# w_in in plain fp32 instead of three split products

## The chip, the cores and the metric

One core of one Trainium2 chip runs the whole layer. The metric is the device time of one execution in microseconds (us). The engines have short names in profiles: PE is TensorE (matrix products, into PSUM), DVE is VectorE, ACT is ScalarE, POOL is GpSimd, SP is the engine that issues nearly all transfers. PEld is PE's loading of the stationary operand. Each engine runs its own instructions in program order and waits on semaphores for the others.

## The reference

A decoder layer for 256 tokens of width 2048, all in float32:

```python
h = rms_norm(x, norm1_w[l])
z = h @ w_in[l]                       # 2048 x 8192
u, q, k, v = z[..., :1024], z[..., 1024:2048], z[..., 2048:3072], z[..., 3072:4096]
g_ssm, g_attn = sigmoid(z[..., 4096:6144]), sigmoid(z[..., 6144:])
y_ssm  = s5_branch(u, ...)            # diagonal state space, 64 groups, then a GLU
y_attn = diff_attention(q, k, v, ...) # 8 heads, two softmaxes each
merged = g_ssm * (y_ssm @ w_proj_ssm[l]) + g_attn * (y_attn @ w_proj_attn[l])
x = x + merged @ w_out[l]
h2 = rms_norm(x, norm2_w[l])
x = x + hierarchical_moe(h2, ...)     # 32 experts, top group of 4, top 2 of its 8
return rms_norm(x, final_norm_w)
```

The change concerns the second line alone. The matrix w_in is 64 MB; the expert weights that follow are 384 MB.

## The kernel before

**The stages.** The program has three parts in time. In the first, w_in is multiplied, and the state-space branch and the attention are computed between its pieces. In the second, the five dense products (the GLU, the two projections, w_out) run. In the third, a loop over items, each 32 slots of one expert, gathers tokens, multiplies them with that expert's three matrices and adds the result back.

**The product with w_in.** x is transposed by PE, two of sixteen 128-row blocks to a PSUM bank, and multiplied by norm1_w on its way to SBUF (L765). w_in comes in 128 pieces of 256 rows by 512 columns, 512 KB each, through a ring in SBUF (L348): piece p lies in place p % RAW, and is loaded as soon as piece p - RAW has been consumed (semaphore piece_used). 4 pieces are a chunk, 8 a block of 512 columns of z; there are 32 chunks (`w_in_chunk`, L1378). For a block, PE adds sixteen products into one bank for each half of the tokens; ACT takes it to SBUF with the row scale of the norm (`block_out`, L539).

**The split.** PE multiplies operands of the type fp32r here, to which float32 values are cast. x and w_in are each split into such a high part and the difference: ACT casts to fp32r (`high_w`, L482, for w_in; L487 for x), POOL subtracts for w_in (`low_w`, L712), DVE for x (`low_hT`, L761), and PE adds x_hi w_hi, x_hi w_lo and x_lo w_hi into the same bank. The low part of w_in overwrites its raw piece; the high part has a ring of its own of HIS places.

**What runs between the chunks.** PE's order is written out by hand: after chunk 0 the transposes of the state-space parameters (L1350, L1357); after chunk 5 those of u (L1394); after chunks 5 to 8 a quarter of stage A each (L1407, L1414, L1424: powers of the state matrix against u); after chunks 15 to 18 a quarter of stage C each (L1444, L1447: the output of the scan); after chunk 19 the transposes of q and k, and from chunk 20 on six rounds of softmax (L1477, L1488, L1500). All of these wait for DVE, which computes the parameters (L784 to L850), four quarters for stage A (`start_quarter`, `raise_`, L858 to L882, then semaphore bp_ok, L906), the scan over 32 time steps (L935 to L941), the operands of stage C (L945, L949, the rotation of q and k at L961 to L966, four quarters more up to L977), and the softmax (L990 to L1009). A quarter of DVE's work waits for PE to have used the one before.

**POOL** also copies u into place (L721) and clears a tile (L724), between the low parts of pieces 23 and 24 and of pieces 27 and 28.

**SP** issues x, the first RAW pieces, some small loads of parameters, and then each next piece; other small loads stand at fixed pieces (`p == RAW + 3`, `p == 4 * PPC + RAW + 1` and others), so they follow the same number of consumed pieces whatever RAW is. After the last piece it loads the dense matrices into the same ring, and later the experts'.

Of the kernel before, what the change touches and what calls it, by code (L numbers as in the profile page):

```python
# [5 lines left out]
F32 = mybir.dt.float32  # L6
# [3 lines left out]
ALU = mybir.AluOpType  # L10
ACT = mybir.ActivationFunctionType
# [3 lines left out]
P = 128  # L15
D = 2048
T = 256
TT = T // P
KT = D // P
W = 1024  # L20
WK = W // P
BLK = 512
# [6 lines left out]
PK = 2  # L29
PF = PK * BLK  # L30
RAW, HIS = 6, 4
# [47 lines left out]
def hybrid_block(nc, a, out):  # L79
    ctx = ExitStack()  # L80
    with ctx:
# [108 lines left out]
        def raw_piece(p):  # L190
            r = p % RAW
            o_ = (r if r < 4 else r + HIS) * PF
            return slice(o_, o_ + PF)

        def hi_piece(p):
            o_ = (4 + p % HIS) * PF
            return slice(o_, o_ + PF)

        def low_h(n):

            if n < 4:
                return bcw_r[:, n * BLK:(n + 1) * BLK], bcw[:, n * BLK:(n + 1) * BLK]
            o_ = HTL + (n - 4) * BLK
            return ring_r[:, o_:o_ + BLK], ring[:, o_:o_ + BLK]

        hT_lo = [low_h(kt // 2)[0][:, (kt % 2) * T:(kt % 2 + 1) * T] for kt in range(KT)]
# [24 lines left out]
        def raw_half(hc):  # L231
# [52 lines left out]
            "sum_ps sig_ok swr_ok swt_ps swt_sb gcol_ok ag_ok at_ps at_ok dn_ps dn_hi dn_lo piece_used whi_ok wlo_ok hx_ok hl_ok d_in "  # L284
# [184 lines left out]
        def _(act):  # L469
# [5 lines left out]
            def high_w(p):  # L475

                if p >= N_PIECE:
                    return
                act.wait_ge(w_full[p % RAW], 16 * (p // RAW + 1))
                if p >= HIS:  # L480
                    act.wait_ge(S["piece_used"], p - HIS + 1)
                act.activation(ring_r[:, hi_piece(p)], ring[:, raw_piece(p)], ACT.Copy).then_inc(S["whi_ok"], 1)  # L482


            for n in range(8):
                act.wait_ge(S["v_free"], n + 1)
                act.activation(ht_r[:, n * BLK:(n + 1) * BLK], low_h(n)[1], ACT.Copy).then_inc(S["hx_ok"], 1)  # L487
                if n < HIS:
                    high_w(n)

# [108 lines left out]
            for c in range(N_WIN):  # L599
# [96 lines left out]
        def _(pool):  # L696
# [12 lines left out]
            def low_w(p):  # L709

                pool.wait_ge(S["whi_ok"], p + 1)
                pool.tensor_tensor(ring_r[:, raw_piece(p)], ring[:, raw_piece(p)], ring_r[:, hi_piece(p)].bitcast(F32),  # L712
                                   ALU.subtract).then_inc(S["wlo_ok"], 1)

            for p in range(N_PIECE):
                low_w(p)
                if p == PPC * (PE_A[0] + 1) - 1:
                    pool.wait_ge(S["uj_in"], 16 * 8)
                    pool.wait_ge(S["v_free"], 8)
                    pool.wait_ge(S["ss_done"], 2)  # L720
                    pool.tensor_copy(up, yp.rearrange("p i (g m) -> p g i m", g=16)).then_inc(S["up_ok"], 1)  # L721
                if p == PPC * (PE_A[0] + 2) - 1:
                    pool.wait_ge(S["ut_ok"], 1)
                    pool.memset(xa[:, 2048:4096], 0.0).then_inc(S["tq_zero"], 1)  # L724
# [20 lines left out]
        def _(v):  # L745
# [12 lines left out]
            def low_hT(n):  # L758
                lo_, f = low_h(n)
                v.wait_ge(S["hx_ok"], n + 1)  # L760
                v.tensor_tensor(lo_, f, ht_r[:, n * BLK:(n + 1) * BLK].bitcast(F32), ALU.subtract).then_inc(S["hl_ok"], 1)  # L761
# [555 lines left out]
        def _(pe):  # L1317
# [42 lines left out]
            def w_in_chunk(k):  # L1360
# [5 lines left out]
                for p in range(PPC * k, PPC * (k + 1)):  # L1366
                    if b == 0:
                        pe.wait_ge(S["hl_ok"], p + 1)
                    pe.wait_ge(S["wlo_ok"], p + 1)
                    w_hi = ring_r[:, hi_piece(p)].rearrange("p (k n) -> p k n", k=PK)  # L1370
                    w_lo = ring_r[:, raw_piece(p)].rearrange("p (k n) -> p k n", k=PK)
                    for kk in range(PK):
                        kt = PK * (p % (2 * PPC)) + kk
                        for t in range(TT):
                            x_hi = ht_r[:, kt * T + t * P:kt * T + (t + 1) * P]
                            x_lo = hT_lo[kt][:, t * P:(t + 1) * P]
# [383 lines left out]
```

## Time and profile before

| | us |
|---|---|
| median of 3 runs | 1879.05 |
| lowest and highest | 1871.33, 1882.45 |
| the profiled execution | 1878.32 |
| its span, first to last instruction | 1876.6 |
| PE, DVE, ACT, POOL busy in the span | 1438.1, 1003.1, 540.7, 356.7 |
| mean granted share of TensorE's clock | 0.907 |

The profile is of one execution. Its page gives busy shares, forty equal slices of the span, the chain of work that ended last, and groups of equal instructions; further views give single instructions in order of time, who waited for whom, and sums by stretch. A plain fp32 product of PE appears as two records, an fp32r product as one. A record's duration overlaps the next one's, so the pace of PE is read from where records start.

### The profile page before, as it was taken

To read this page: it belongs to the slowest core of one execution; us is meant where nothing else is said; L and a number is where in the kernel's file an instruction comes from. 1 tells how busy PE (TensorE), PEld (TensorE's weight loads), DVE (VectorE), ACT (ScalarE), POOL (GpSimd) and SP (SyncE) were. 2 spreads that over 40 slices of the span, in tenths; PEclk is the share of its full clock that TensorE was granted. 3 is DMA by queue.
4 is the path that set the end of the run, shared out by engine and by line. 5 is a ranking of instruction groups with operands and counts; after the bars stand their busy time and mean duration, and the time that the engine had idled before them with its cause. 6 is when DMAs were issued, how large, how long until landed. Compare 5 with 4: busy or idle time off the path is not lost.

```text
span 1876.6 us, 23609 instructions
## 1 busy us (share of the span) xinstructions
PE 1438.1 (77%) x8518; PEld 828.6 (44%) x8519; DVE 1003.1 (53%) x1682; ACT 540.7 (29%) x752; POOL 356.7 (19%) x162
## 2 busy tenths in 40 slices
PE   5977898067999899897777777767777877777775
PEld 4766786056778677676222222222222222222221
DVE  4966489873566565454454443535345444353444
ACT  4422133023564343332222121222222212222222
POOL 5833268044578500010000000000000000000000
PEclk9967689588999999899998988989899998998998
DMA  6722145034445455456899999999996999999996
GB/s 183 191 77 78 45 159 179 0 115 125 135 146 177 159 170 198 170 185 264 336 418 418 417 418 417 419 417 419 416 418 278 418 417 419 417 420 416 418 417 247
DMA packets 144651, 522.58 MB, mean 278 GB/s; under 512 B 21856, under 2 KB 26400, under 8 KB 111200
## 3 DMA queue, kind: packets, MB, share of 16 engines
q1 hardware_dynamic: 142448, 520.40, 71.9%
q0 software_dynamic: 400, 1.32, 0.2%
q8 instruction: 29, 0.48, 0.1%
q10 hardware_dynamic: 1760, 0.28, 0.1%
q14 instruction: 14, 0.11, 0.0%
HBM read 515.41 MB, written 2.10 MB: 276 GB/s over the span
## 4 chain that ended last, share of the span: by engine, by line
DMA 36%; PE 32%; DVE 19%; issue 5%; ACT 3%; POOL 2%; SPq 1%; ACTq 1%; DVEq 0%; PEldq 0%
DMA r<-in_expert_w_up 36%; PE pb L1532 10%; PE pb L1679 6%; PE pb L1378 4%; POOL ring_r L712 2%; PE pb L1713 2%; PE pb L1424 2%; DVE r L858 1%; DVE r L861 1%; PE pb L1414 1%; PE pb L1646 1%; DVE xa L863 1%; DVE xa L860 1%; PE pb L1727 1%; SPq L439 1%
## 5 line engine op out<-in xcount | busy, mean ns | idle before, releaser
L712 POOL TENSOR_TENSOR ring_r<-ring,ring_r 128x1024 fp32r<-128x1024 f32 x128 | 333.0, 2616 | 286.9 <-ACT ring_r L482 286.2
L1378 PE MATMUL pb<-ring_r,ht_r 128*128 128x512 f32 x1024 | 327.2, 401 | 14.2 <-POOL ring_r L712 9.2
L1378 PEld LDWEIGHTS pb<-ring_r,ht_r 128*128 128x128 f32 x1024 | 195.5, 194 | 62.7 <-POOL ring_r L712 12.3
L482 ACT ACTIVATE ring_r<-ring 128x1024 fp32r<-128x1024 f32 x128 | 134.9, 1058 | 255.8 <-PE pb L1378 209.0
L1290 DVE TENSOR_TENSOR xa<-xa,pb 128x512 f32<-128x512 f32 x264 | 169.4, 682 | 10.5 <-PE pb L1728 10.3
L1727 PE MATMUL pb<-z_r,ht_r 128*128 128x512 f32 x264 | 126.5, 479 | 43.4 <-PE pb L1713 21.8
L1283 DVE TENSOR_TENSOR ypk_r<-pb,z_r 128x512 fp32r<-128x512 f32 x132 | 91.4, 692 | 124.2 <-ACT z_r L686 124.2
L686 ACT ACTIVATE z_r<-pb 128x512 fp32r<-128x512 f32 x132 | 78.9, 598 | 246.4 <-PE pb L1713 246.4
L1679 PE MATMUL pb<-r,ht 128*32 128x512 f32 x528 | 84.5, 771 | 74.6 <-DMA r<-in_expert_w_up 74.6
L1679 PE MATMUL pb<-ring,ht 128*32 128x512 f32 x1056 | 126.3, 595 | 10.9 <-DMA ring<-in_expert_w_up 10.9
L1271 DVE COPY z<-pb 128x512 f32<-128x512 f32 x33 | 22.8, 692 | 203.6 <-PEq L1683 203.6
L1727 PEld LDWEIGHTS pb<-z_r,ht_r 128*128 128x128 f32 x264 | 52.3, 198 | 176.3 <-DVE xa L1290 109.8
L1532 PE MATMUL pb<-r_r,z_r 128*128 128x512 f32 x288 | 112.9, 392 | 0.0
L1728 PE MATMUL pb<-ypk_r,ht_r 128*128 128x512 f32 x264 | 106.8, 405 | 0.0
L680 ACT ACTIVATE z<-pb 128x512 f32<-128x512 f32 x33 | 19.7, 597 | 296.7 <-PE pb L1646 296.7
L1378 PE MATMUL pb<-ring_r,bcw_r 128*128 128x512 f32 x256 | 103.2, 403 | 0.0
L589 ACT ACTIVATE r_r<-ring 128x2048 fp32r<-128x2048 f32 x35 | 66.7, 1915 | 121.2 <-DMA ring<-in_w_out 44.9
L1378 PE MATMUL pb<-ring_r 128*128 128x512 f32 x256 | 101.1, 395 | 0.0
L1713 PE MATMUL pb<-r,z 128*32 128x512 f32 x528 | 87.1, 790 | 15.3 <-DVE z L1279 15.3
L1045 DVE TENSOR_TENSOR ring_r<-ring,r_r 128x2048 fp32r<-128x2048 f32 x35 | 79.9, 2311 | 30.9 <-ACT r_r L589 30.7
L1646 PE MATMUL pb<-z,ht 128*32 128x512 f32 x544 | 72.4, 653 | 14.8 <-PE pb L1679 10.2
L1679 PE MATMUL pb<-s,ht 128*32 128x512 f32 x528 | 63.5, 598 | 25.1 <-issue 25.1
(320 smaller groups left out, 2096.7 us busy)
## 6 DMA issues: line engine op xcount, KB each, us to landing
ring<-in_w_in SPq DMA_DIRECT2D x128, 512.0 KB, 3.8
s<-in_expert_w_gate SPq DMA_DIRECT2D x32, 2048.0 KB, 21.6
ring<-in_expert_w_gate SPq DMA_DIRECT2D x32, 2048.0 KB, 23.5
ring<-in_expert_w_up SPq DMA_DIRECT2D x32, 2048.0 KB, 25.7
r<-in_expert_w_up SPq DMA_DIRECT2D x32, 2048.0 KB, 26.8
r<-in_expert_w_down SPq DMA_DIRECT2D x32, 2048.0 KB, 23.3
ring<-in_expert_w_down SPq DMA_DIRECT2D x32, 2048.0 KB, 22.8
ring<-in_w_out SPq DMA_DIRECT2D x8, 2048.0 KB, 7.7
```

The lines of the kernel that those rows point to most:

```text
L482: act.activation(ring_r[:, hi_piece(p)], ring[:, raw_piece(p)], ACT.Copy).then_inc(S["whi_ok"], 1)
L712: pool.tensor_tensor(ring_r[:, raw_piece(p)], ring[:, raw_piece(p)], ring_r[:, hi_piece(p)].bitcast(F32), ALU.subtract).then_inc(S["wlo_ok ...
L1045: v.tensor_tensor(raw_half(hc)[1], raw_half(hc)[0], r45_r[:, hi_slot(hc)].bitcast(F32), ALU.subtract).then_inc(S["lo_ok"], 1)
L1283: v.tensor_tensor(ys_lo[:, n], pb[5 + n % 2][:], ys_hi[:, n].bitcast(F32), ALU.subtract).then_inc(S["dn_lo"], 1)
L1290: v.tensor_tensor(xs, xs, pb[(7, 1)[m % 2]][:], ALU.add).then_inc(S["sc_free"], 1)
L1378: ins = pe.matmul(pb[b0 + t][:], x_, w_[:, kk, :], start=(kt == 0 and j == 0), stop=(kt == KT - 1 and j == 2))
L1532: ins = pe.matmul(pb[b0 + t][:], x_, w_[:, kk, :], start=(first and kk == 0 and j == 0), stop=(last and kk == HK - 1 and j == 2))
L1646: ins = pe.matmul(pb[0][32 * n:32 * n + 32, :], sel[:, t], h2b[n][:, t].rearrange("p j d -> p (j d)"), start=(t == 0), stop=(t == TT - 1))
L1679: ins = pe.matmul(pb[2 + part][32 * g_:32 * g_ + 32, :], xT[:, kt % 4, kt // 4, :], wv[:, kk, :], start=(kt < 4), stop=(kt >= KT - 4))
L1713: ins = pe.matmul(pb[5 + n % 2][32 * k:32 * k + 32, :], aTe[:, k, :], wv[:, k, (n % 2) * BLK:(n % 2 + 1) * BLK], start=True, stop=True)
L1727: pe.matmul(bank, swt[:, t * P:(t + 1) * P], ys_hi[:, n], start=True, stop=False)
L1728: pe.matmul(bank, swt[:, t * P:(t + 1) * P], ys_lo[:, n], start=False, stop=True).then_inc(S["sc_ps"], 1)
```

## The change

x is kept whole after its transposes, and so is each piece of w_in; PE multiplies the two in plain fp32, one product in place of three. The casts of ACT, the subtractions of POOL and DVE, their four semaphores, and the ring of high parts are gone. The ring holds ten raw pieces, all of them in flight at first, in place of six raw and four high ones.

```diff
-RAW, HIS = 6, 4
+RAW = 10
...
         def raw_piece(p):
-            r = p % RAW
-            o_ = (r if r < 4 else r + HIS) * PF
+            o_ = (p % RAW) * PF
             return slice(o_, o_ + PF)
...
@@ ACT
-            def high_w(p):
...
-                act.activation(ring_r[:, hi_piece(p)], ring[:, raw_piece(p)], ACT.Copy).then_inc(S["whi_ok"], 1)
-            for n in range(8):
-                act.wait_ge(S["v_free"], n + 1)
-                act.activation(ht_r[:, n * BLK:(n + 1) * BLK], low_h(n)[1], ACT.Copy).then_inc(S["hx_ok"], 1)
-                if n < HIS:
-                    high_w(n)
...
-                high_w(PPC * (c + 1))
                 if 0 <= r < 6:
                     exps(r)
-                for p in range(1, PPC):
-                    high_w(PPC * (c + 1) + p)
@@ POOL
-            def low_w(p):
...
-            for p in range(N_PIECE):
-                low_w(p)
-                if p == PPC * (PE_A[0] + 1) - 1:
-                    pool.wait_ge(S["uj_in"], 16 * 8)
...
-                if p == PPC * (PE_A[0] + 2) - 1:
-                    pool.wait_ge(S["ut_ok"], 1)
...
+            pool.wait_ge(S["uj_in"], 16 * 8)
+            pool.wait_ge(S["v_free"], 8)
+            pool.wait_ge(S["ss_done"], 2)
+            pool.tensor_copy(up, yp.rearrange("p i (g m) -> p g i m", g=16)).then_inc(S["up_ok"], 1)
+            pool.wait_ge(S["ut_ok"], 1)
+            pool.memset(xa[:, 2048:4096], 0.0).then_inc(S["tq_zero"], 1)
@@ DVE
             for n in range(8):
                 bank = v_bank()
-                v.tensor_tensor(low_h(n)[1].rearrange("p (k t) -> p k t", k=2), bank[:].rearrange("p (k t) -> p k t", k=2),
+                v.tensor_tensor(hT[:, 2 * n:2 * n + 2], bank[:].rearrange("p (k t) -> p k t", k=2),
                                 bc(w1c[:, 2 * n:2 * n + 2], 2, T), ALU.mult).then_inc(S["v_free"], 1)
-                if n:
-                    low_hT(n - 1)
-            low_hT(7)
@@ PE
                     if b == 0:
-                        pe.wait_ge(S["hl_ok"], p + 1)
-                    pe.wait_ge(S["wlo_ok"], p + 1)
...
+                        pe.wait_ge(S["v_free"], p + 1)
+                    pe.wait_ge(w_full[p % RAW], 16 * (p // RAW + 1))
...
-                            for j, (x_, w_) in enumerate(((x_hi, w_hi), (x_hi, w_lo), (x_lo, w_hi))):
-                                ins = pe.matmul(pb[b0 + t][:], x_, w_[:, kk, :], start=(kt == 0 and j == 0),
-                                                stop=(kt == KT - 1 and j == 2))
+                            ins = pe.matmul(pb[b0 + t][:], hT[:, kt, t * P:(t + 1) * P], wv[:, kk, :], start=(kt == 0),
+                                            stop=(kt == KT - 1))
```

On PE, before, the transposes of x are followed by chunk 0 and the transposes of the parameters; ht_r and bcw_r hold the high and low parts of x, ring_r those of w_in.

```order
L1341 MATMUL pb<-ident,xa 128x128 x32
L1378 MATMUL pb<-ring_r,ht_r 128x512 x2
L1378 MATMUL pb<-ring_r,bcw_r 128x512
...
L1350 MATMUL pb<-ident,ypk 128x32 x3
L1357 MATMUL pb<-ident,ypk 128x128 x8
```

The same place in the change, and on to the first quarter of stage A:

```order
L1291 MATMUL pb<-ident,xa 128x128 x32
L1324 MATMUL pb<-ring,ht 128x512 x16
L1300 MATMUL pb<-ident,ypk 128x32 x3
L1307 MATMUL pb<-ident,ypk 128x128 x8
L1324 MATMUL pb<-ring,ht 128x512 x80
L1340 MATMUL pb<-ident,xa 128x128 x16
L1353 MATMUL pb<-ident,xa 128x128 x16
L1360 MATMUL pb<-r,xa 128x32 x16
L1370 MATMUL pb<-r 128x64 x16
```

The places of the stages between the chunks stay; a chunk is 16 products where it was 48.

On POOL, before, the copy of u (xa<-ypk) and the clearing of its tile stand between the low parts of w_in (ring_r).

```order
L707 MEMSET st 128x64
L712 TENSOR_TENSOR ring_r<-ring,ring_r 128x1024 x24
L721 COPY xa<-ypk 128x2048
L712 TENSOR_TENSOR ring_r<-ring,ring_r 128x1024 x4
L724 MEMSET xa 128x2048
L712 TENSOR_TENSOR ring_r<-ring,ring_r 128x1024 x100
L727 MEMSET wp 128x256
```

In the change the same two stand directly behind the first clearings.

```order
L674 MEMSET r 128x2048
L675 MEMSET st 128x64
L680 COPY xa<-ypk 128x2048
L682 MEMSET xa 128x2048
L685 MEMSET wp 128x256
```

All 128 subtractions are gone, and nothing else of POOL's changed its order.

## Rows read from the trace of the kernel before

**Rows 1.** The page, forty slices: POOL's busy tenths, and GB/s.

```profile
POOL 5833268044578500010000000000000000000000
...
GB/s 183 191 77 78 45 159 179 0 115 125 135 146 177 159 170 198 170 185 264 336 418 418 417 418 417 419 417 419 416 418 278 418 417 419 417 420 416 418 417 247
```

**Rows 2.** The chain that ended last: start us, us, engine and line.

```profile
573.72 10.91 PE pb L1378 x48
...
634.53 3.03 PE pb L1378 x12
...
877.87 3.51 PE pb L1612 x32
```

**Rows 3.** Stretches: us, busy PE, PEld, DVE, ACT, POOL, clock, DMA, GB/s.

```profile
132.00:242.00 110.00, 88.86 (x384) 78.60 (x384) 61.88 (x87) 21.05 (x26) 30.63 (x12) 0.70 0.18 58
...
323.00:373.00 50.00, 0.00 (x0) 0.00 (x0) 44.82 (x113) 1.63 (x3) 2.57 (x2) 0.54 0.03 11
```

**Rows 4.** Waits of PE up to 640 us: total us, times, longest.

```profile
PE pb L1444 <- DVEq L977: 72.5, 4, 51.1
PE pb L1407 <- DVEq L906: 28.1, 4, 8.5
...
PE pb L1378 <- POOL ring_r L712: 9.2, 7, 3.1
...
PE pb L1488 <- DVEq L1009: 5.9, 5, 2.6
```

**Rows 5.** Timeline of DVE, parameters and first quarter: start us, us, what.

```profile
40.19 0.26 DVE L780 COPY par<-pb 128x96 f32<-128x96 f32 x1 [3.67 <-PE pb L1350]
...
52.17 0.19 DVE L820 TENSOR_TENSOR par<-par 128x32 f32<-128x32 f32 x1
...
52.78 2.39 DVE L822 TENSOR_TENSOR par<-par 128x32 f32<-128x32 f32 x1
...
112.74 0.69 DVE L863 TENSOR_TENSOR xa<-r 128x512 f32<-128x512 f32 x1
```

**Rows 6.** The page's groups: busy us, mean ns, idle before and releaser.

```profile
L712 POOL TENSOR_TENSOR ring_r<-ring,ring_r 128x1024 fp32r<-128x1024 f32 x128 | 333.0, 2616 | 286.9 <-ACT ring_r L482 286.2
...
L1290 DVE TENSOR_TENSOR xa<-xa,pb 128x512 f32<-128x512 f32 x264 | 169.4, 682 | 10.5 <-PE pb L1728 10.3
```

**Rows 7.** Timeline of DVE, 326 to 382 us: scan steps, then stage C.

```profile
332.08 0.22 DVE L935 TENSOR_TENSOR r<-st,par 128x64 f32<-128x64 f32 x1
...
333.19 0.23 DVE L935 TENSOR_TENSOR r<-st,par 128x64 f32<-128x64 f32 x1
...
339.79 3.47 DVE L945 MEMSET r<- 128x4096 f32 x1 [1.09 <-issue]
...
363.03 0.29 DVE L875 TENSOR_TENSOR r<-sml,par 128x128 f32<-128x128 f32 x1 [0.16 <-DVE z L966]
...
372.34 0.69 DVE L863 TENSOR_TENSOR xa<-r 128x512 f32<-128x512 f32 x1
```

**Rows 8.** Timeline of PE in the expert stage, plain fp32.

```profile
925.30 1.92 PE L1679 MATMUL pb<-s,ht 128*32 128x512 f32 x16 [0.73 <-issue]
927.03 1.91 PE L1679 MATMUL pb<-ring,ht 128*32 128x512 f32 x16
```

**Rows 9.** Timeline of PE, transposes of x and the first w_in records.

```profile
13.54 1.97 PE L1341 MATMUL pb<-ident,xa 128*128 128x128 f32 x8 [1.63 <-DVE bcw L765]
...
26.44 1.11 PE L1341 MATMUL pb<-ident,xa 128*128 128x128 f32 x4 [1.64 <-DVE ring L765]
27.21 1.20 PE L1378 MATMUL pb<-ring_r,ht_r 128*128 128x512 f32 x2
```

**Rows 10.** Timeline of PE, stage A: the first quarter, then the fourth.

```profile
117.12 6.88 PE L1414 MATMUL pb<-r,xa 128*128 128x32 f32 x32
...
230.40 4.11 PE L1414 MATMUL pb<-r,xa 128*128 128x32 f32 x32
234.81 7.06 PE L1424 MATMUL pb<-r 128*128 128x64 f32 x32 [0.30 <-PE pb L1414]
```

More of the change, by code:

```diff
@@ L190, in raw_piece @@
         def raw_piece(p):
-            r = p % RAW
-            o_ = (r if r < 4 else r + HIS) * PF
+            o_ = (p % RAW) * PF
             return slice(o_, o_ + PF)
[L195 to L206, printed above, removed]
         d_b = sml[:, 0:W]
@@ L283, in hybrid_block @@
             "iota_ok acc_ok tabc_ok tab_ps fw_in sel_ok xg_ps xg_sb xt_ps xt_sb gate_ps gate_sb up_ps up_sb "
-            "sum_ps sig_ok swr_ok swt_ps swt_sb gcol_ok ag_ok at_ps at_ok dn_ps dn_hi dn_lo piece_used whi_ok wlo_ok hx_ok hl_ok d_in "
+            "sum_ps sig_ok swr_ok swt_ps swt_sb gcol_ok ag_ok at_ps at_ok dn_ps dn_hi dn_lo piece_used d_in "
             "gb_in hi_ok lo_ok half_used alo_ok si_ok istep sc_ps sc_free item_chunk moe_ok fss_done "
@@ L474, in _ @@
             load_c(act, 1, "ssm_c_im")
-            def high_w(p):
[L477 to L481, printed above, removed]
-                act.activation(ring_r[:, hi_piece(p)], ring[:, raw_piece(p)], ACT.Copy).then_inc(S["whi_ok"], 1)
-            for n in range(8):
-                act.wait_ge(S["v_free"], n + 1)
-                act.activation(ht_r[:, n * BLK:(n + 1) * BLK], low_h(n)[1], ACT.Copy).then_inc(S["hx_ok"], 1)
-                if n < HIS:
-                    high_w(n)
             act.wait_ge(S["x_in"], 32)
@@ L707, in _ @@
             pool.memset(st_j[:, 0], 0.0).then_inc(S["st0_ok"], 1)
-            def low_w(p):
-                pool.wait_ge(S["whi_ok"], p + 1)
-                pool.tensor_tensor(ring_r[:, raw_piece(p)], ring[:, raw_piece(p)], ring_r[:, hi_piece(p)].bitcast(F32),
-                                   ALU.subtract).then_inc(S["wlo_ok"], 1)
-            for p in range(N_PIECE):
-                low_w(p)
-                if p == PPC * (PE_A[0] + 1) - 1:
-                    pool.wait_ge(S["uj_in"], 16 * 8)
-                    pool.wait_ge(S["v_free"], 8)
-                    pool.wait_ge(S["ss_done"], 2)
-                    pool.tensor_copy(up, yp.rearrange("p i (g m) -> p g i m", g=16)).then_inc(S["up_ok"], 1)
-                if p == PPC * (PE_A[0] + 2) - 1:
-                    pool.wait_ge(S["ut_ok"], 1)
-                    pool.memset(xa[:, 2048:4096], 0.0).then_inc(S["tq_zero"], 1)
+            pool.wait_ge(S["uj_in"], 16 * 8)
[4 more added lines that the diff above has]
+            pool.memset(xa[:, 2048:4096], 0.0).then_inc(S["tq_zero"], 1)
             pool.wait_ge(S["y2_ok"], 1)
@@ L756, in _ @@
             v.wait_ge(S["norms_in"], 32)
[L758 to L761, printed above, removed]
             for n in range(8):
                 bank = v_bank()
-                v.tensor_tensor(low_h(n)[1].rearrange("p (k t) -> p k t", k=2), bank[:].rearrange("p (k t) -> p k t", k=2),
+                v.tensor_tensor(hT[:, 2 * n:2 * n + 2], bank[:].rearrange("p (k t) -> p k t", k=2),
                                 bc(w1c[:, 2 * n:2 * n + 2], 2, T), ALU.mult).then_inc(S["v_free"], 1)
-                if n:
-                    low_hT(n - 1)
-            low_hT(7)
             v.wait_ge(S["ss_done"], 2)
@@ L1367, in w_in_chunk @@
                     if b == 0:
-                        pe.wait_ge(S["hl_ok"], p + 1)
-                    pe.wait_ge(S["wlo_ok"], p + 1)
-                    w_hi = ring_r[:, hi_piece(p)].rearrange("p (k n) -> p k n", k=PK)
-                    w_lo = ring_r[:, raw_piece(p)].rearrange("p (k n) -> p k n", k=PK)
+                        pe.wait_ge(S["v_free"], p + 1)
+                    pe.wait_ge(w_full[p % RAW], 16 * (p // RAW + 1))
+                    wv = ring[:, raw_piece(p)].rearrange("p (k n) -> p k n", k=PK)
                     for kk in range(PK):
@@ L1374, in w_in_chunk @@
                         for t in range(TT):
-                            x_hi = ht_r[:, kt * T + t * P:kt * T + (t + 1) * P]
-                            x_lo = hT_lo[kt][:, t * P:(t + 1) * P]
-                            for j, (x_, w_) in enumerate(((x_hi, w_hi), (x_hi, w_lo), (x_lo, w_hi))):
-                                ins = pe.matmul(pb[b0 + t][:], x_, w_[:, kk, :], start=(kt == 0 and j == 0),
-                                                stop=(kt == KT - 1 and j == 2))
+                            ins = pe.matmul(pb[b0 + t][:], hT[:, kt, t * P:(t + 1) * P], wv[:, kk, :], start=(kt == 0),
+                                            stop=(kt == KT - 1))
                             if kt == KT - 1:
```

## The prediction

> **What bounds the kernel now.** I read the busy slices first, to split the span [rows 1]: each is 47 us long, GpSimd (POOL) works in the first fourteen, to about 640 us, and the DMA moves no more than 191 GB/s in any of these; from the twenty-first on it stands at 416 to 420 but for one slice and the last. The change touches only the first part, the product with w_in. Its last piece is multiplied at 634.53 + 3.03 = 637.6 us by the chain of waits [rows 2]. The 1876.6 - 637.6 = 1239 us behind it start from there and keep their code; a gain or loss of the first part arrives at the end whole.
>
> Next the table of stretches [rows 3]. From 323 to 373 us TensorE (PE) does nothing at all, while VectorE (DVE) is busy for 45 of these 50 us; from 132 to 242 PE is busy for 89 of 110. The table of waits says for whom PE waits [rows 4]: 72.5 us for the DVE work ahead of stage C (once 51.1, three times 7.1), 28.1 us for that ahead of stage A (once 8.5, three times 6.5), 9.2 us for the low parts from POOL, 5.9 us for the softmax.
>
> Why is DVE slow? In its timeline two equal instructions stand side by side [rows 5]: a 128x32 product at L820 takes 0.19 us, the next like it, at L822, 2.39 us, and seven more up to L829 take as long as that. One low part at POOL lasts 2.6 us [rows 6], and DVE instructions that read and write SBUF wait out its length. Between 326 and 372 us, where POOL stands still, none of them is slow: a scan step takes 1.11 us, a quarter of stage C 10 us [rows 7].
>
> **The change, part by part.** All durations come from the profiled execution, 1878.3 us with a span of 1876.6; the median of the three timed runs, 1879.05, is 0.04% above it.
>
> *PE's own work.* A product of 128x512 is three fp32r records now; 48 of them, a chunk of 16 products, take 10.91 us [rows 2], 0.227 each and 0.68 a product. 512 products (32 chunks of 4 pieces, each with 2 row blocks of w_in and 2 halves of the tokens) make 349 us. A plain fp32 product of 512 columns stands in the expert stage: two records each, four products side by side in column groups. 16 records there, four rounds, take 927.03 - 925.30 = 1.73 us [rows 8]: 0.433 a round, 0.866 a product. There the weights have 32 columns, here 128. Bounds: below, 0.86 (the first round of a run is the slow one); above, the load of 128 weight columns in the open: 32 records of a 36-column product, which are little but loads, take 3.51 us [rows 2], 0.11 each, so 0.866 + 0.22 = 1.09. I take 0.866, because the fp32r records load 128 columns each and still follow one another every 0.227 us, so most of a load is hidden in half the time. Price: 512 x (0.866 - 0.680) = **+95 us**; a chunk goes from 11.3 us, with what lies between two of them, to 14.3.
>
> *The first matmul.* PE's transposes of x are paced by DVE, which multiplies a bank and then subtracts beside POOL; PE idles 1.6 us ahead of the last bank, as of most, and the first w_in record starts at 27.21 [rows 9]. The subtraction goes, with the ScalarE (ACT) cast ahead of it. The second pair of banks starts at 13.54 and takes 1.97 us; six banks at this pace end at 19.5, and there the first w_in record can start: **-7.7**. Bounds: nothing, if the first pieces are late, and -9. A piece is 0.5 MB, 1.3 us at the 418 GB/s of rows 1, and has been on its way since the start.
>
> *The removed waits of PE.* The 9.2 us for POOL go, since PE now waits for the DMA alone: a piece is wanted every 3.5 us, 150 GB/s. For each wait on DVE the longer PE chunk is set against the shorter DVE chain:
> - Stage A, first: the DVE chain runs from 40.19 to 113.4 [rows 5]. It starts at about 37, after chunk 0, and loses at least the 17 us of those eight products (8 x 2.2), so it is ready by 93. PE gets there at 19.5 + 6 x 14.3 + 3 (parameters, low clock at the start) + 5 (the turn of u), about 113. Cover 20 us.
> - Stage A, three more, and stage C, three: a quarter takes 10 us undisturbed [rows 7], at stage A with 1 us of copies ahead. PE has a chunk of 14.3 us in that time. Cover 3 us; if it is gone, 3 us come back at each of the six.
> - Scan to stage C: 32 steps x 1.11 = 36 us, then 339.79 to 373.0, 33 us undisturbed [rows 7], 70 us with the start. PE has seven chunks, 100 us. Cover 30 us; the wait of 51.1 us goes.
> - Softmax: five waits of up to 2.6 us; the longer chunk alone, 3.0 us, covers each, with nothing gained on DVE.
>
> Together **-115.7 us** (72.5 + 28.1 + 9.2 + 5.9). Bounds: -116, and -63 if DVE stays as slow as it is (rival 1).
>
> *TensorE's clock.* From 132 to 242 us, stage A, the granted clock is 0.70 on the mean [rows 3]: most of it lies at the lower level, 1.2 GHz, after PE's idle time ahead of each quarter. The same 32 small products take 6.88 us in the first quarter and 4.11 in the fourth [rows 10]. Without the idle time I count on half of that difference in three quarters: **-4**. Bounds 0 and -31 (rival 3).
>
> *Moved at no cost.* SP issues ten pieces ahead of the small loads instead of six; PE wants the first of these after chunk 0, 15 us behind its first w_in record, and the delay of four issues shows only if it is longer than that. Later loads hang on the same counts of consumed pieces as before (18 for u, 37 for the Toeplitz tiles). POOL's copy of u stood between low parts and now follows its DMA alone; chunk 5 hides it, and were it late by all of its DMA, the 5 us of the turn of u would come twice. ACT loses 136 casts, and no other work of ACT is later for it.
>
> Sum: 95 - 7.7 - 115.7 - 4 = -32, so 1878.3 - 32 = **1846 us**. What is late next is PE itself: from 20 to about 605 us it would hardly wait.
>
> The page "SBUF — State Buffer" of the Trainium skill (section "Who interferes with whom") says that only the port pair shared by DVE and GpSimd causes contention among engines, and that it is held for a whole instruction. By that rule the stalls go with POOL's subtractions, and rival 1 gets nothing; the trace agrees as far as the 2.39 us of rows 5 stand beside the 2.6 of rows 6.
>
> **Rivals.**
> 1. *DVE stays slow* (slower). While POOL stands still from 326 us, PE, ACT and the w_in loads stand still too, so one of them could be what holds DVE up. Then only the longer chunks shorten the waits, by 3.0 us each: 10.6 us remain at stage A's three (19.6 - 9), 30 at the scan (51.1 - 21), 12.4 at stage C's three (21.4 - 9), 53 together: 1899 us. It decides against the change from three fifths of these 53 us on. Against it: in the expert stage, with PE and the DMA at work, a DVE addition of 512 columns takes 0.68 us [rows 6], though it reads one operand from PSUM; and the slow instructions have POOL's length.
> 2. *Every pass pays what an fp32r record pays.* Four passes of 0.227 us make 0.907 us a product: 512 x 0.227 = 116 instead of 95, so 1867 us. For it: the weights have 128 columns, as in those records. Against it: rows 8, where a product takes 0.866.
>  The page "FP8 and Floating Point Precision" of the Trainium skill (section "TensorE Precision Notes") gives true fp32 four passes through the array. Taken with the three records of before, a product grows by a third by it, which is this rival.
> 3. *The clock stays high in stage A.* All four quarters then take 4.1 us for each of two groups of small products instead of about 7 (23 us), and four chunks lose the slow start of 2 us (8 us): 27 us more than I count, 1819 us. For it: no idle time is left there. Against: in the fourth quarter the second group still takes 7.06 us, just after the first took 4.11 [rows 10].
> 4. *The weight loads come into the open*: 1024 x 0.11 = 113 us, 1959 us. The fp32r chunk of rows 2 speaks against it.
>
> **How the numbers follow.** Forecast 1846 (its own range 1830 to 1862): 0.64. Rival 1: 0.08. Rival 2: 0.09. Rival 3: 0.12. Rival 4: 0.03. The rest, 0.04, is spread evenly. A measurement of this kernel can tell about 0.5%, 9.4 us, from no change. Faster by more than that (below 1869.6): forecast, rival 3 and most of rival 2, 0.85. Slower: rivals 1 and 4 but for a part, 0.09. Within: 0.06. The range takes in rivals 2 and 3: 1814 to 1870.
>
> **What would show it.** Right: w_in records 0.43 us apart; the first at 19 to 21 us; no PE wait over 3 us for DVE between 20 and 600 us; the scan over in about 40 us; the 128x32 products of the parameters all at 0.2 us; w_in ending near 605 us; 1239 us behind it. Wrong: DVE instructions of over 2 us with POOL silent (rival 1), records 0.45 (rival 2) or 0.54 us apart (rival 4). A time outside the range with w_in ending near 605 would mean that the stretch behind it doesn't simply move.

## The result: 1811.3 us, and where the gain came from

The changed kernel takes 1811.31 us (median of four runs, 1809.1 to 1811.9), the kernel before 1877.53 us beside it: a ratio of 0.9647, with an interval of 0.9616 to 0.9678. That is 66 us of gain where the prediction has 32, and 2.7 us below the range's lower end. The profiled span is 1809.9 us, 66.7 below the one of before.

POOL is all but silent, and the granted clock (PEclk, tenths of full speed, forty slices) stays up. First the clock's row of the page before, then two rows of the page after:

```profile
PEclk9967689588999999899998988989899998998998
```

```profile
POOL 1000000000000000100000000000000000000000
PEclk9988899999999999998999889989989998999898
```

The last long piece of the chain of waits that belongs to w_in (start us, us, engine and line; the answer to [rows 2]) ends at 540.36 + 27.72 = 568.1 us:

```profile
540.36 27.72 PE pb L1324 x64
```

Before, w_in ended at 637.6. So 69.5 us were gained in the stretch that the change touches, and the 1241.8 us behind it are 2.8 longer than before; nothing was gained there.

PE's waits up to 572 us (total us, times, longest; the answer to [rows 4]):

```profile
PE pb L1291 <- DVE ht L718: 2.2, 2, 1.8
...
PE pb L1353 <- ACT r L475: 1.5, 5, 0.3
```

The four waits of the prediction are gone: 72.5, 28.1, 9.2 and 5.9 us. What is left on DVE up to the end of w_in are 2.2 us in the transposes of x, ahead of the first product.

PE's start, in its timeline (start us, us, line, tiles; the answer to [rows 9]): the last bank of x, then the first chunk of w_in. The first record starts at 18.63, 8.6 us earlier than before.

```profile
17.48 1.31 PE L1291 MATMUL pb<-ident,xa 128*128 128x128 f32 x8 [0.34 <-DVE ht L718]
18.63 13.90 PE L1324 MATMUL pb<-ring,ht 128*128 128x512 f32 x32
```

From the first start to the last of these 32 records lie 13.31 us, 0.429 each: a product costs 2 x 0.429 = 0.859 us.

DVE's scan, which POOL's low parts slowed before, runs without a stall (two starts of a step and its last instruction; the answer to [rows 7]). A step takes 1.13 us with PE, ACT and the w_in loads all at work:

```profile
209.81 0.23 DVE L885 TENSOR_TENSOR r<-st,par 128x64 f32<-128x64 f32 x1 [0.25 <-DVE st L867]
...
210.94 0.22 DVE L885 TENSOR_TENSOR r<-st,par 128x64 f32<-128x64 f32 x1
...
246.28 0.19 DVE L891 TENSOR_TENSOR st<-st,r 128x32 f32 x1
```

What the prediction did not count stands in PE's groups by shape. First the kernel before, up to 638 us (line, operation, tiles, count | busy us, mean ns | idle before and its releaser): stage A's small products, stage C's, and the transposes ahead of stage A.

```profile
L1424 PE MATMUL pb<-r 128*128 128x64 f32 x128 | 28.2, 422 | 1.2 <-PE pb L1414 1.2
L1414 PE MATMUL pb<-r,xa 128*128 128x32 f32 x128 | 24.7, 370 | 0.0
L1447 PE MATMUL pb<-xa,r 128*32 128x128 f32 x256 | 16.6, 399 | 0.0
L1407 PE MATMUL pb<-ident,xa 128*128 128x128 f32 x64 | 15.2, 427 | 28.1 <-DVEq L906 28.1
L1444 PE MATMUL pb<-xa,r 128*32 128x128 f32 x128 | 10.8, 420 | 72.5 <-DVEq L977 72.5
```

The same groups of the kernel after, up to 572 us:

```profile
L1370 PE MATMUL pb<-r 128*128 128x64 f32 x128 | 27.1, 409 | 1.2 <-PE pb L1360 1.2
L1360 PE MATMUL pb<-r,xa 128*128 128x32 f32 x128 | 14.8, 275 | 0.0
L1393 PE MATMUL pb<-xa,r 128*32 128x128 f32 x256 | 10.1, 273 | 0.0
L1353 PE MATMUL pb<-ident,xa 128*128 128x128 f32 x64 | 8.8, 280 | 1.8 <-ACT r L475 1.5 <-PE pb L1324 0.3
...
L1390 PE MATMUL pb<-xa,r 128*32 128x128 f32 x128 | 6.7, 275 | 0.8 <-PE pb L1324 0.8
```

These are the same instructions in the same counts, and four of the five groups now stand near 275 ns instead of 370 to 427. The reason shows in the first quarter of stage C, in the timeline of the kernel before (its first eight products, the second eight and sixteen, and the last sixteen):

```profile
373.34 0.65 PE L1444 MATMUL pb<-xa,r 128*32 128x128 f32 x8 [51.11 <-DVEq L977]
...
374.59 0.68 PE L1444 MATMUL pb<-xa,r 128*32 128x128 f32 x8
375.02 1.11 PE L1447 MATMUL pb<-xa,r 128*32 128x128 f32 x16
...
377.58 0.89 PE L1447 MATMUL pb<-xa,r 128*32 128x128 f32 x16
```

and of the kernel after:

```profile
308.90 0.43 PE L1390 MATMUL pb<-xa,r 128*32 128x128 f32 x8
309.12 0.65 PE L1393 MATMUL pb<-xa,r 128*32 128x128 f32 x16
```

The windows of the two quarters (us; busy PE, PEld, DVE, ACT, POOL; clock; DMA share; GB/s), before and after, show a granted clock of 0.53 and of 1.00:

```profile
373.30:378.40 5.10, 5.06 (x96) 4.89 (x96) 0.00 (x0) 0.00 (x0) 0.00 (x0) 0.53 0.01 3
```

```profile
308.20:311.10 2.90, 2.83 (x96) 2.59 (x96) 0.00 (x0) 0.36 (x1) 0.00 (x0) 1.00 0.54 186
```

The wait ahead of these products was charged a second time, as products that run at the lower level of the clock (1.2 of 2.4 GHz); that the wait is the reason, two of the runs below show. Only L1370 keeps its price.

Added up from one start of a PE record to the next, over the w_in stretch, the terms are these; the first column is the prediction's:

| Term | forecast, us | measured, us |
|---|---|---|
| 512 products of w_in | +95 | +91.6 (512 x (0.859 - 0.680)) |
| first w_in record | -7.7 | -8.6 |
| waits for DVE and POOL | -115.7 | -115.7 |
| PE at the lower clock level | -4 | -30 |
| waits of PE for ACT (2.6 at L1394, 1.8 at L1465) | none | -3.6 |
| not assigned | none | -3 |
| sum, up to the end of w_in | -32 | -69.5 |

The -30 are: L1414 -9.9, stage C's four quarters -9.1 (5.1 to 2.83 us each), L1407 -5.1, L1424 -1.2, the q and k turns -1.1, and -3.7 for w_in records that ran at half speed (15.2 us above the usual pitch before, 11.4 after). L1407's -5.1 has 1.5 us of new waits for ACT in it (L1353 in the table of waits), so PE's waits for ACT fell by 2 us on balance.

### The profile page after: what moved, and what is told of

Its sections match the earlier page's. It is cut to its first block, busy times and chain, and to the rows that moved or that the text cites. A ratio compares the mean times of both kernels' runs of the same rounds, so it can differ in the third digit from the quotient of the medians.

```text
span 1809.9 us, 22189 instructions
## 1 busy us (share of the span) xinstructions
PE 1494.6 (83%) x8006; PEld 702.0 (39%) x8007; DVE 783.1 (43%) x1674; ACT 405.9 (22%) x616; POOL 23.9 (1%) x34
## 4 chain that ended last, share of the span: by engine, by line
PE 54%; DMA 37%; DVE 3%; ACT 2%; issue 2%; SPq 2%; DVEq 0%; ACTq 0%
DMA r<-in_expert_w_up 36%; PE pb L1324 25%; PE pb L1478 11%; PE pb L1625 7%; PE pb L1659 2%; SPq L426 2%; PE pb L1370 1%; PE pb L1592 1%; PE pb L1673 1%; PE pb L1360 1%; PE pb L1674 1%; DMA par<-in_norm_w 1%; ACT L650 1%; PE pb L1463 1%; ACT z_r L654 1%
## 5 line engine op out<-in xcount | busy, mean ns | idle before, releaser
L1324 PE MATMUL pb<-ring,ht 128*128 128x512 f32 x1024 | 452.8, 602 | 5.0 <-PE pb L1324 1.9
L1324 PEld LDWEIGHTS pb<-ring,ht 128*128 128x128 f32 x1024 | 195.6, 193 | 250.2 <-issue 243.5
L510 ACT ACTIVATE z<-pb,par 128x512 f32<-128x512 f32 x24 | 16.5, 687 | 258.0 <-PE pb L1324 257.9
L1659 PE MATMUL pb<-ring,z 128*32 128x512 f32 x528 | 70.3, 605 | 0.0
L1625 PEld LDWEIGHTS pb<-r,ht 128*32 128x32 f32 x528 | 16.5, 125 | 129.3 <-DMA r<-in_expert_w_up 98.9
L1223 DVE TENSOR_TENSOR z<-z,pb 128x128 f32<-128x128 f32 x33 | 9.5, 288 | 129.3 <-ACT z L650 129.3
```

Of the source, the lines that this page charges most:

```text
L1324: ins = pe.matmul(pb[b0 + t][:], hT[:, kt, t * P:(t + 1) * P], wv[:, kk, :], start=(kt == 0), stop=(kt == KT - 1))
L1625: ins = pe.matmul(pb[2 + part][32 * g_:32 * g_ + 32, :], xT[:, kt % 4, kt // 4, :], wv[:, kk, :], start=(kt < 4), stop=(kt >= KT - 4))
L1659: ins = pe.matmul(pb[5 + n % 2][32 * k:32 * k + 32, :], aTe[:, k, :], wv[:, k, (n % 2) * BLK:(n % 2 + 1) * BLK], start=True, stop=True)
```

## The experiments

Two questions were open. Was it POOL that slowed DVE, and by what? And is it the clock that doubled the gain, or did something else in the old chunks cost time? Theory P: POOL's subtraction reads SBUF and holds DVE up for the length of its one instruction. Theory C: a wait of PE also costs clock, in the small products behind it. Rivals: the ACT casts or the ring's depth did it, and the clock only follows. The kernel before ran again beside each group of experiments, with medians from 1874.8 to 1880.3 us, so a difference of some 5 us from the kernel after is not clear of noise.

### Putting POOL's work back, reading or only writing

To the kernel after, an instruction of POOL per piece was added whose result nobody uses. In the first run it reads SBUF, in the second it only writes:

```diff
+                    if k == 2:
+                        sp.wait_ge(S["wlo_ok"], N_PIECE)
...
+            def low_w(p):
...
+                if p >= 4:
+                    pool.wait_ge(S["piece_used"], p - 3)
+                pool.tensor_tensor(ring[:, 10240:11264], ht[:, 0:1024], ht[:, 0:1024], ALU.subtract).then_inc(S["wlo_ok"], 1)   # first run
+                pool.memset(ring[:, 10240:12288], 0.0).then_inc(S["wlo_ok"], 1)   # second run
...
```

SP's third dense load waits for the last of them. The time behind w_in is no longer for it: 1239.1 and 1241.3 us.

> The changed kernel, with 128 subtractions given back to POOL: same shape (128x1024), one for each piece of w_in, paced by the pieces that PE has consumed. They read x in SBUF and write a place that nobody reads, and PE never waits for them. Theory P (POOL's subtractions held DVE up): single DVE instructions of 2.2 to 2.9 us come back, PE waits again for stage A, the scan and stage C, less than before by 2.7 us for each chunk in between: about 11 + 32 + 13 us and some clock with them, so 1865 to 1890 us against 1811. Rival (DVE was held up by the ACT casts, the products or the loads of before): 1811 within 5 us, and DVE's small products stay at 0.2 us.

> The changed kernel, with 128 POOL instructions that only write SBUF (clearings of 128x2048, about 1.8 us each), paced like those of the run before this one. Theory P in its narrow form (the lock is between two readers): 1811 within 5 us, and DVE stays fast. Its wide form (any POOL work on SBUF holds DVE up): three quarters of the loss of the reading run, 1850 to 1870 us.

The reading form takes 1830.8 us (0.9737, 0.9712 to 0.9762, against the kernel before), 19.5 more than the kernel after; the writing form 1808.0 (0.9614, 0.9589 to 0.964), no more. POOL is busy in both (line, operation, tiles, count | busy us, mean ns | idle and releasers), reading:

```profile
L684 POOL TENSOR_TENSOR ring<-ht 128x1024 f32<-128x1024 f32 x128 | 259.4, 2027 | 301.0 <-PE pb L1338 274.2 <-PEq L1346 21.1 <-DVE ht L732 5.0
```

and only writing:

```profile
L684 POOL MEMSET ring<- 128x2048 f32 x128 | 232.0, 1813 | 308.5 <-PE pb L1338 278.1 <-PEq L1346 25.1 <-DVE ht L732 5.0
```

With the reading form the slow DVE instructions are back, as in [rows 5], in DVE's timeline (start us, us, line):

```profile
45.07 0.19 DVE L786 TENSOR_TENSOR par<-par 128x32 f32<-128x32 f32 x1
45.18 1.92 DVE L787 TENSOR_TENSOR par<-par 128x32 f32<-128x32 f32 x1
```

and PE's largest wait on DVE with them (total us, times, longest):

```profile
PE pb L1404 <- DVEq L941: 18.4, 4, 15.4
```

A stall is about as long as one POOL instruction (1.9 of 2.03 us). So theory P stands for the form that reads; the two forms differ in their operation too, a subtraction and a clearing. The size was missed: 1865 at least was expected. Between two POOL instructions, 3.4 us apart, DVE is free for 1.5 us here; in the kernel before for 0.3 us. DVE's stalls add up to some 87 us here and to some 141 before.

The page "SBUF — State Buffer" of the Trainium skill (section "Who interferes with whom") says that a DVE instruction with two inputs in SBUF contends with a GpSimd instruction that reads SBUF and not with one that only writes it. The two runs agree, 19.5 us against none.

### Putting ACT's casts back, alone and with POOL

```diff
+            def high_w(p):
...
+                act.activation(ring_r[:, 11264:12288], ht[:, 0:1024], ACT.Copy).then_inc(S["whi_ok"], 1)   # both runs
...
+            def low_w(p):   # second run
...
+                pool.wait_ge(S["whi_ok"], p + 1)
+                pool.tensor_tensor(ring_r[:, 10240:11264], ht[:, 0:1024], ht[:, 1024:2048], ALU.subtract).then_inc(S["wlo_ok"], 1)
...
```

> The changed kernel, with the 128 casts of 128x1024 given back to ACT at their old places in its order, reading x and writing a place that nobody reads. Theory C (what went beyond the forecast came from TensorE's clock, and a little from a product's pace): ACT's casts delay its copies out of PSUM by under a microsecond each, 1811 to 1820 us. Rival A (the turns of u, stage A and q and k got faster because ACT no longer stands in casts): 1825 to 1845 us, with the turns of stage A back at 3.8 us from 2.5.

> The changed kernel, with both loads of before given back: ACT's 128 casts, and behind each a POOL subtraction of two different operands into fp32r, as before; nobody waits for either. It is the kernel before with plain products in place of split ones and its wait for POOL taken out. The lighter subtraction alone gave 20 us (2.03 us each, one in 3.5 us); one of 2.5 us and the casts should give more. Theory P with the clock: DVE instructions of 2.3 us, PE waits of 30 to 45 us for DVE, 10 us more of TensorE at the lower clock, 5 us for the casts: 1850 to 1870 us. Rival (POOL's share is small and what made before slow was the split product's own chain from load to cast to subtraction to product): 1830 to 1840.

The casts alone come to 1816.6 us (0.9668, 0.9644 to 0.9692), 5 us more than the kernel after; the intervals of the two overlap, so the difference is not shown by the times. In the trace PE's waits for ACT up to the end of w_in go from 3.9 to 9.4 us, which fits the term of ACT in the table. Rival A of this run, 1825 us at least, falls. With POOL behind them it is 1855.9 us (0.9891, 0.9855 to 0.9926), and PE waits for DVE (its waits, total us, times, longest):

```profile
PE pb L1421 <- DVEq L958: 32.5, 4, 25.6
```

POOL's instruction takes 2.49 us here, 318 us in all. 45 us lie between this run and the kernel after, and with the casts alone 5 of them: some 40 of the change's 66 us, an estimate, are thus POOL's silence, with the products as they are now. Two short waits of PE for DVE in stage A, of 1.7 and 2.1 us, left the 32-column products behind them at 3.66 us: not every wait is charged twice.

### The split products without POOL

In the kernel before, POOL's subtraction goes. PE keeps its three products, but x_hi w_lo is left out and x_lo w_hi taken twice in its place, so the low part of w_in is missing from the result:

```diff
-                low_w(p)
...
-                    pe.wait_ge(S["wlo_ok"], p + 1)
+                    pe.wait_ge(S["whi_ok"], p + 1)
...
-                            for j, (x_, w_) in enumerate(((x_hi, w_hi), (x_hi, w_lo), (x_lo, w_hi))):
+                            for j, (x_, w_) in enumerate(((x_hi, w_hi), (x_lo, w_hi), (x_lo, w_hi))):
...
```

> The kernel before, three fp32r products and all, without POOL's subtractions: the third product takes x_lo w_hi a second time in place of x_hi w_lo, so the low part of w_in is left out. Theory P: the waits go without plain fp32, a chunk stays at 11.2 us, and PE is the bound; w_in ends near 500 us, 1740 us with a range of 1725 to 1765, since seven chunks of 11.2 just cover the scan and one chunk a quarter. Then the plain product itself costs some 70 us and POOL's silence gives 135. Rival (the gain needs the plain product): no faster than 1811.

1738.9 us (0.9258, 0.9234 to 0.9283). POOL's silence alone is thus worth some 139 us, and the plain products with what goes with them cost 72 of these. It is about the time that a split would have whose low part of w_in came without work for POOL.

The run also parts the waits from the plain products as the reason of the higher clock. PE multiplies fp32r records here as in the kernel before, and its waits for POOL and, but for the start, for DVE are gone. PE's timeline, stage A's first quarter:

```profile
100.50 3.66 PE L1412 MATMUL pb<-r,xa 128*128 128x32 f32 x32
```

That is 6.88 us in [rows 10]; the three quarters behind it take 3.66, 3.66 and 4.33 us, and stage C's steps 0.40 to 0.43 and 0.62 to 0.65 us, as in the kernel after. The 4.33 us have no long wait ahead of them and stay open.

### The depth of the ring

```diff
-RAW = 10
+RAW = 6
```

> The changed kernel with six raw pieces in flight in place of ten. Theory P: no step of PE waits for a piece in either, 1811 us within 4 us. Rival R (the deeper ring is part of the gain): 1820 us or more, with waits of PE for the DMA of w_in.

1809.4 us (0.9633, 0.9605 to 0.9662): the ten pieces in flight are worth nothing here. PE waits for no piece of w_in in either run.

### Taking the lower clock away

Theory C says that what still runs at the lower level can be bought back. In the kernel after that is stage A: PE's timeline in the first quarter (start us, us, line):

```profile
108.81 3.82 PE L1360 MATMUL pb<-r,xa 128*128 128x32 f32 x32
112.94 7.06 PE L1370 MATMUL pb<-r 128*128 128x64 f32 x32 [0.30 <-PE pb L1360]
120.31 5.46 PE L1324 MATMUL pb<-ring,ht 128*128 128x512 f32 x6 [0.30 <-PE pb L1370]
```

and its window, laid out as above:

```profile
113.00:120.00 7.00, 7.00 (x32) 6.81 (x32) 1.28 (x3) 0.00 (x0) 0.00 (x0) 0.50 0.00 0
```

PE doesn't rest here: it is busy for 7.00 of 7.00 us and has 0.50 of its clock. Ahead of it lie 3.8 us of 32-column products and the transposes. In this experiment the pieces of the following w_in chunk are put between the groups: one behind the transposes, one behind the 32-column products, two behind the 64-column ones, with DVE's next quarter a step earlier:

```diff
+            quarter_a(0)
...
+                if q < NQ - 1:
+                    quarter_a(q + 1)
...
-            def stage_a(q):
+            def stage_a(q, k):
...
+                w_in_chunk(k, 0, 1)
...
+                w_in_chunk(k, 1, 2)
...
+                w_in_chunk(k, 2, PPC)
...
```

> The changed kernel, with the chunks 6 to 9 put inside stage A: behind the transposes of a quarter one piece, behind its first products a second, behind its second products the other two; DVE computes the next quarter ahead of its copies of the scan's input. The clock theory: large products between the small ones keep TensorE at 2.4 GHz, the second products take 3.6 us in place of 7.06, and four chunks lose their slow start (2.8, 1.4, 2.7, 1.4 us): 1790 us, 1785 to 1800. Rival: the clock falls as before, or DVE comes late: 1811 within 5 us.

1789.9 us (0.9528, 0.9498 to 0.9558), 21.4 below the kernel after and the fastest full version here. The same products in its timeline:

```profile
112.22 3.65 PE L1366 MATMUL pb<-r,xa 128*128 128x32 f32 x32
116.03 5.22 PE L1329 MATMUL pb<-ring,ht 128*128 128x512 f32 x8
121.09 3.68 PE L1377 MATMUL pb<-r 128*128 128x64 f32 x32
```

and the window of the four quarters:

```profile
100.00:225.00 125.00, 121.14 (x520) 72.71 (x520) 60.67 (x209) 14.99 (x26) 1.81 (x1) 0.99 0.33 106
```

7.06 has become 3.68 us, with no instruction taken away. Over the four quarters the 64-column products give 12.7 us, w_in records 6.2.

### Putting waits in

The opposite of it: 18 idle DVE products ahead of each of the last three quarters of stage C make PE wait there, with POOL silent.

```diff
+                if q:
+                    for _ in range(18):
+                        steps(v.tensor_tensor(tmp[:, 0, 0:512], tmp[:, 1, 0:512], tmp[:, 1, 0:512], ALU.mult))
                 v.sem_inc(S["ca_ok"], 1)
```

> The changed kernel, with 18 DVE products of 0.69 us (into a place that nobody reads) ahead of each of the last three quarters of stage C. DVE's slack there is about 3.6 us, so PE waits some 9.4 us three times, 28 us. The clock theory: each wait also lets TensorE's clock fall, so that a quarter of stage C takes 5.1 us in place of 2.8 and the chunk behind starts slowly: 36 to 42 us in all, 1847 to 1853. Rival (a wait costs its own length): 1836 to 1841.

1843.5 us (0.9809, 0.9776 to 0.9841), between the two expectations. PE's timeline shows which half of the theory held:

```profile
338.15 0.65 PE L1393 MATMUL pb<-xa,r 128*32 128x128 f32 x8 [9.11 <-DVEq L930]
338.55 1.11 PE L1396 MATMUL pb<-xa,r 128*32 128x128 f32 x16
339.40 0.68 PE L1393 MATMUL pb<-xa,r 128*32 128x128 f32 x8
```

and the windows are those of the quarter and the chunk behind:

```profile
338.10:343.10 5.00, 4.89 (x96) 4.65 (x96) 0.00 (x0) 0.00 (x0) 0.00 (x0) 0.57 0.02 3
343.30:357.40 14.10, 13.97 (x32) 6.00 (x32) 13.38 (x30) 2.39 (x4) 0.00 (x0) 1.00 0.47 151
```

Behind this wait a step takes 0.68 and 1.11 us, as in the kernel before, and the quarter 4.9 us instead of 2.83: the wait of 9.1 us costs 11.2. The chunk behind it has its full clock from the start. The quarters behind the other two waits, of 9.2 and 9.1 us, take 4.3 and 4.1 us. Together that is 27.5 us of waits and 4.8 us in the quarters, 32.3 us, where the medians differ by 32.2. (The profiled execution itself is the slowest of the four, 1849.7 us; some 6 us of it are not assigned.) So the clock's price lies here in the quarters alone, 1.2 to 2.1 us a wait, and none of it in the chunks.

### Shorter subtractions

If DVE waits for one POOL instruction, shorter ones should stall it less. In the kernel before the subtraction is cut into four of 256 columns, or two of 512; the third run adds the interleave of stage A to the four:

```diff
+                for n in range(NLOW):
+                    s = 1024 // NLOW
+                    raw = slice(raw_piece(p).start + s * n, raw_piece(p).start + s * (n + 1))
+                    hi = slice(hi_piece(p).start + s * n, hi_piece(p).start + s * (n + 1))
+                    pool.tensor_tensor(ring_r[:, raw], ring[:, raw], ring_r[:, hi].bitcast(F32),
+                                       ALU.subtract).then_inc(S["wlo_ok"], 1)
...
-                    pe.wait_ge(S["wlo_ok"], p + 1)
+                    pe.wait_ge(S["wlo_ok"], NLOW * (p + 1))
...
```

> The kernel before, with POOL's subtraction of 128x1024 written as four of 128x256 (same bytes, same products, nothing left out). Theory L, a DVE instruction with two SBUF inputs waits to the end of the one POOL instruction that is under way: each stall shrinks from about 2.4 us to about 0.6 us, PE's waits for DVE fall from 115.7 us to 20 to 45 us, the PE that no longer rests keeps its clock for some 10 to 25 us more, and POOL itself may become the pace of a chunk (four instructions of about 0.7 us against four products' 2.72 us): 1785 to 1815 us. Rival R, DVE is held as long as POOL's work for the piece lasts, whatever its instructions: POOL's busy time and DVE's stalls stay, 1870 to 1890 us.

> The same with two subtractions of 128x512. Theory L: stalls of about 1.2 us, PE's waits for DVE 50 to 75 us, 1820 to 1850 us, between the kernel before and the four-way cut. Rival R: 1870 to 1890 us.

> The four-way cut of the subtraction, and stage A's instructions on PE taken apart by pieces of the chunk behind them, as in the kernel after with the interleave (which came to 1789.9 us). If clock and stalls are what the earlier runs showed, the cover of stage A takes away most of the DVE waits that the cut leaves and the clock loss behind them (21.4 us in the kernel after): 20 us below the cut alone, 1760 to 1795 us. Rival: POOL's four instructions set the pace of the chunks, and a PE that waits for POOL gains nothing from the cover: within 5 us of the cut alone.

1833.0 us for four (0.9776, 0.9734 to 0.9818), 1853.8 for two (0.9885, 0.9852 to 0.9917), 1811.2 for four with the interleave (0.9652, 0.9622 to 0.9682). All three are slower than expected with theory L, by 18, 4 and 16 us, and both cuts are faster than rival R has them (L: a DVE instruction waits for the one POOL instruction under way; R: for POOL's whole work on the piece). The stalls got shorter, as L says, but the gain of the two cuts stayed about half of L's. For both cuts, one reason is that there were more stalls as they got shorter. DVE's timeline in the scan shows it, first of the kernel before:

```profile
315.47 2.28 DVE L940 TENSOR_TENSOR st<-st,r 128x32 f32 x1
...
317.89 0.23 DVE L935 TENSOR_TENSOR r<-st,par 128x64 f32<-128x64 f32 x1
```

then of the four-way cut:

```profile
268.19 0.69 DVE L940 TENSOR_TENSOR r<-st,par 128x64 f32<-128x64 f32 x1
268.81 0.77 DVE L941 TENSOR_TENSOR r<-st,par 128x64 f32<-128x64 f32 x1
269.72 0.55 DVE L943 TENSOR_TENSOR st<-st,r 128x64 f32 x1
```

Of its groups, POOL's:

```profile
L717 POOL TENSOR_TENSOR ring_r<-ring,ring_r 128x256 fp32r<-128x256 f32 x512 | 391.1, 803 | 160.6 <-ACT ring_r L483 160.3
```

and among PE's waits that for the scan:

```profile
PE pb L1449 <- DVEq L982: 53.0, 4, 44.2
```

Before, one DVE instruction of the scan in three or so is slow by a whole POOL instruction; with the cut nearly every one is slow by a quarter of it. In these rows the two engines take turns, one instruction each. What shrinks is the wait of a short chain (stage A: 28.1, 12.7, 3.8 us); the long one, the scan with stage C behind it, still costs PE 53.0 of 72.5. And POOL pays for the cut: 391 us instead of 333.

With four there is a second reason, a single instruction. Late in w_in a DVE product of 128x1024, of which the next one takes 1.23 us, took 35.68 us; POOL ran 53 of its short subtractions without a gap meanwhile, and DVE's ended 1.1 us behind the last of them. DVE's timeline, POOL's, and PE's, which then waits for what DVE does next:

```profile
529.82 35.68 DVE L1026 TENSOR_TENSOR xa<-xa,r 128x1024 f32<-128x1024 f32 x1
```

```profile
527.48 36.95 POOL L717 TENSOR_TENSOR ring_r<-ring,ring_r 128x256 fp32r<-128x256 f32 x53
```

```profile
587.56 1.94 PE L1522 MATMUL pb<-ident,xa 128*128 128x128 f32 x8 [15.57 <-DVE z_r L1059]
```

So w_in ends at 570.6 us, 67 us earlier than before, but 1256.1 us follow in place of 1239. With the interleave the same instruction took 35.68 us again, w_in ends at 553.4 and 1255.1 us follow. An estimate from these rows: with 1239 us behind w_in the two medians would be some 1816 and 1795 us, at the upper ends of the ranges expected. The two-way cut has no such instruction, and 1240.5 us behind w_in. Why DVE got no turn for so long there stays open; theory L, one stall for one POOL instruction, doesn't hold for it.

Summed over DVE's instructions up to 640 us (each against the shortest of its line and form), the stalls are 140.7 us before, 142.9 with two, 137.4 with four, and 1.1 in the kernel after. With four, 43 of the 137 us are in two instructions, the one above and one of 9.25 us.

The interleave gave its 22 us on top of the cut, as it gave 21 to the kernel after, so the rival that POOL's pace would take them falls.

## Why the prediction was wrong in size

- **The mechanism and its sign held.** The waits went, all four of them (115.7 us). DVE stood ready 27 us ahead of stage C's first quarter (30 argued), 4 to 6 us ahead of the next quarter there and in stage A (3 argued) and 51 us ahead of stage A's first (20 argued). The scan took 36.5 us, from 209.81 to 246.28, and no DVE instruction was slow. Rival 1 (DVE stays slow) fell with this trace, and the run with POOL reading shows the cause.
- **The product's price was close.** 0.859 against the 0.866 taken from the expert stage; 3.4 us of the miss. Rival 2 (0.907 us a product, records 0.45 us apart) fell: they stand 0.429 us apart, and a product takes 26% more than its three fp32r records did (0.859 to 0.680). Rival 4 (0.54 us apart) fell as well: the weight loads stay hidden. The page "FP8 and Floating Point Precision" of the Trainium skill (section "TensorE Precision Notes") gives true fp32 four passes through the array. Counted against three records that would be a third more, where this case shows 26%; as an estimate by it, a pass is a quarter of 0.859, 0.215 us, against the 0.227 of an fp32r record.
- **The first record** at 18.63 instead of 19.5: 0.9 us of the miss.
- **The step that failed is the one on TensorE's clock: -4 forecast, -30 measured.** It looked at stage A alone and took half of one difference in three quarters (6.88 to 4.11). The real terms are larger in two ways. In stage A the whole difference came, and to a lower end (3.66 us in three quarters, 3.82 in the first), and in the transposes ahead of these products as well: 16 us. And other places paid the clock too: stage C 9.1 us, the rest 4.8. The rows for it were in the trace of before: sixteen products of 128 columns at 1.11 us behind the wait of 51.1, and 0.89 us for the fourth such group of the same quarter. The run with waits put in (2.83 us become 4.1 to 4.9) and the one with split products and no such waits (6.88 us become 3.66) show that the price goes with the waits.
- **Rival 3 (the clock stays high in stage A) had nearly the right time, in part by luck.** It put 1819, 27 us below the forecast: 23 from both groups of small products in each quarter and 8 from the chunks' slow starts, less the 4 counted. Of the two groups the 32-column one came (9.9 us). The 64-column one stayed, 7.06 us in three quarters of four, and so did slow starts, 5.46 us for six w_in records: what the rival wanted there took the interleave. Its argument against, 7.06 us just behind a group at 4.11, held. What made up for them were the transposes and stage C, which it does not name.
- **ACT counted at nothing** was 3.6 us: two short waits of PE for copies that stood behind casts. The run with the casts alone gives 5 us, not clear of noise.
- **The 1239 us behind** moved as they should, but for 2.8 us.

Put together, 26 for the clock, 3.6 for ACT, 3.4 for the product and 0.9 for the start make 34 of the 37 us by which w_in ended earlier than forecast (568.1 for 605). About 3 us stay open.

## What to carry to other kernels

A long wait of PE can cost more than its own length, through the clock of the work that stands next (1.2 to 2.1 us behind waits of some 9 here, nothing in stage A behind waits of 1.7 and 2.1): when a change removes waits, look at the small products behind each of them, and take the price from their two durations in the trace. Work for a slow engine is priced by what it does to its neighbour: a subtraction that PE waited for little (9.2 us) cost some 139 us. Where a group of small products runs at the lower clock though PE never rests, put wide products between. And where one engine can hold another up, look for single long instructions before trusting a sum of stalls.

## What was not expected of the hardware

- The granted clock was 0.50 while PE's records filled 7.00 of 7.00 us (32 products of 64 columns after 32 of 32), and 0.99 on the mean when the same products stood between w_in pieces.
- A plain fp32 product with 128 x 512 operands is two records 0.429 us apart; three fp32r records take 0.680 us. Splitting into three saves a fifth of PE's time.
- A POOL instruction that only writes SBUF (1.81 us, 128 times) did not slow DVE; one that reads it (2.03 us) did, for about its whole length.
- Cutting POOL's subtraction into four did not shorten DVE's stalls in step: nearly every instruction of the scan was slow by up to 0.6 us, and POOL's work became 58 us longer.
- One DVE product of 128x1024 that takes 1.23 us elsewhere took 35.68 us while POOL ran 53 subtractions of 128x256 back to back, in both runs with the four-way cut.
